# Two transformer blocks on one core: queries copied from PSUM backwards, bias tables used as fetched

**Profiler page.** The page is one execution under the profiler, slowest core; times in us unless marked ns, Lnnn a source line. Parts: engine busy times, 40 slices in busy tenths (PEclk is TensorE's granted clock), DMA queues, the critical chain, the costliest instruction groups (busy, mean ns, idle before and its releaser), DMA issues.

```text
span 2317.9 us, 30751 instructions
## 1 busy us (share of the span) xinstructions
PE 2276.0 (98%) x12474; PEld 1953.8 (84%) x12474; DVE 1753.9 (76%) x2262; ACT 1371.7 (59%) x1793; POOL 75.0 (3%) x93
## 2 busy tenths in 40 slices
PE   8999999999999999999999999999999999999997
PEld 6898888898888999788899888888888888888885
DVE  6876556977454568655666899989999899989997
ACT  4654444654443454444354477777777777777774
POOL 3100001300000000000000000000000000000000
PEclk9999999999999999999999899999999999999998
DMA  7455554645554435555423589999999999999995
GB/s 251 174 189 187 181 203 148 201 164 191 189 180 159 161 128 200 185 196 182 146 106 139 216 337 380 366 357 358 367 366 368 353 364 368 368 349 364 379 357 193
DMA packets 82134, 583.48 MB, mean 252 GB/s; under 512 B 9488, under 2 KB 10816, under 8 KB 12480
## 3 DMA queue, kind: packets, MB, share of 16 engines
q1 hardware_dynamic: 80352, 568.87, 65.9%
q10 hardware_dynamic: 1632, 12.55, 1.9%
HBM read 580.32 MB, written 1.06 MB: 251 GB/s over the span
## 4 chain that ended last, share of the span: by engine, by line
PE 89%; DVE 7%; DMA 2%; ACT 1%; POOL 1%; issue 0%; ACTq 0%; SPq 0%; DVEq 0%
PE bank L459 27%; PE bank L461 27%; PE bank L460 27%; PE bank L456 5%; DVE wl L1486 3%; DMA raw<-in_ws 2%; PE bank L647 2%; PE bank L693 1%; POOL SM L2187 1%; DVE L L1736 1%; DVE X L1585 0%; DVE SM L1518 0%; DVE X L1530 0%; ACT wh L1085 0%; DVE BIAS L1823 0%
## 5 line engine op out<-in xcount | busy, mean ns | idle before, releaser
L1486 DVE TENSOR_TENSOR wl<-raw,wh 128x1024 fp32r<-128x1024 f32 x706 | 832.2, 1227 | 245.6 <-ACT wh L1085 243.3
L1085 ACT ACTIVATE wh<-raw 128x1024 fp32r<-128x1024 f32 x706 | 706.8, 1054 | 351.7 <-PE bank L461 302.0
L459 PE MATMUL bank<-wh,GH 128*128 128x512 f32 x896 | 352.0, 393 | 0.0
L461 PE MATMUL bank<-wh,GL 128*128 128x512 f32 x896 | 349.3, 390 | 0.0
L460 PE MATMUL bank<-wl,GH 128*128 128x512 f32 x896 | 348.9, 389 | 0.0
L1486 DVE TENSOR_TENSOR wl<-spare,wh 128x1024 fp32r<-128x1024 f32 x264 | 309.7, 1221 | 25.7 <-ACT wh L1085 24.9
L1085 ACT ACTIVATE wh<-spare 128x1024 fp32r<-128x1024 f32 x264 | 264.4, 1054 | 63.9 <-PE bank L461 63.8
L459 PE MATMUL bank<-wh,HH 128*128 128x512 f32 (+1 forms) x768 | 289.4, 377 | 10.3 <-DVE HL L1501 6.2
L461 PE MATMUL bank<-wh,HL 128*128 128x512 f32 (+1 forms) x768 | 287.1, 374 | 0.0
L460 PE MATMUL bank<-wl,HH 128*128 128x512 f32 (+1 forms) x768 | 287.0, 374 | 0.0
L459 PE MATMUL bank<-HH,wh 128*128 128x256 f32 x832 | 239.4, 288 | 1.8 <-DVE HL L2025 1.8
(11 more groups left out here) (248 smaller groups left out, 3394.6 us busy)
## 6 DMA issues: line engine op xcount, KB each, us to landing
raw<-in_ws SPq DMA_DIRECT2D x353, 1024.0 KB, 6.4
spare<-in_ws SPq DMA_DIRECT2D x132, 1024.0 KB, 6.8
more<-in_ws SPq DMA_DIRECT2D x48, 1024.0 KB, 4.8
REL<-in_relb ACTq DMA_DIRECT2D x4, 1508.2 KB, 15.2
once<-in_ws SPq DMA_DIRECT2D x4, 1024.0 KB, 9.9
LNB<-in_ln ACTq DMA_DIRECT2D x3, 1024.0 KB, 5.3
LNB<-in_ln ACTq DMA_DIRECT2D x4, 512.0 KB, 4.5
raw<-in_ws SPq DMA_DIRECT2D x2, 816.0 KB, 4.4
```

The costliest lines, as they stand in the source:

```text
L459: T.q.matmul(o, l[0], r[0], start=start, stop=False)
L461: return T.q.matmul(o, l[1], r[0], start=False, stop=stop)
L1085: A.q.activation(sets[c % NSET][0][:, half * i:half * i + half], raws[stream.place[n]][:, half * i:half * i + half], ACT.Copy).then_inc(*h ...
L1486: V.q.tensor_tensor(wl[:, half * i:half * i + half], raw[:, half * i:half * i + half], wh[:, half * i:half * i + half].bitcast(f32), ALU.s ...
```

**Old kernel.**

- median of 3 runs: 2319.77 us (2319.29 to 2320.27)
- the profiled execution: 2319.24 us
- its span, first to last instruction: 2317.9 us
- PE, DVE, ACT busy: 98%, 76%, 59% of the span
- mean granted clock of PE: 0.991

**Task.**

```python
def neighbourhood_attn(q, k, v, rel_bias):            # kind b, layers 0 and 1
    dr_i = row_idx - r[:, None] + B_MAX_ROWS - 1       # key row minus query row
    dc_i = np.clip(col_idx - qcol + B_WIN_C - 1, ...)  # key column minus query column
    bias = jnp.where(valid, rel_bias[:, dr_i, dc_i], NEG)
    scores = jnp.einsum('brjqhd,brjwkhd->bhrjqwk', qg, kb) * (HEAD_DIM ** -0.5) + bias
    p = jax.nn.softmax(scores, axis=-1)
    out = jnp.einsum('bhrjqwk,brjwkhd->brjqhd', p, vb)

def strided_window_attention(q, k, v, rel_bias, window, dilation):   # kind c, layers 2 and 3
    rel = qi + blk - kj                                # distance
    bias = rel_bias[rel_bucket(jnp.maximum(rel, 0) * dilation)]
    logits = jnp.einsum('bnqhd,bnkhd->bnhqk', qb, kb) * (hd ** -0.5) + bias
    ...
```

**Change tried.** Queries are reversed where they are copied out of PSUM, not on PE, and in whole runs of 128. The query fold of layers 0 and 1 becomes a plain transpose, and the query copies of all four layers read their bank backwards. The score rows are then backwards in layers 2 and 3 too, so the table is used as it comes: its transfer goes straight to `BIAS`, which the scores of layer 1 have to be done with, and the flip with its four copies goes. `t_outputs` of layers 2 and 3 read the transposed weights backwards, as those of kind b do already. The two matrices leave the constants, and the two halves of kind b's table change places.

```diff
-NCONST = 1384
+NCONST = 1128
+        def backwards(v):
+            return v.rearrange("p (a n) -> p a n", n=128)[:, :, ::-1]
...
# t_outputs
-                        if backwards:
-                            weights_t = weights_t.rearrange("p (a n) -> p a n", n=64)[:, :, ::-1]
+                        if turned:
+                            weights_t = backwards(weights_t)
...
# t_fold
-                        ins = t_mm(dst, cols, flipped, True, True) if backwards else T.q.transpose(dst, cols, ident)
+                        ins = T.q.transpose(room[:, a:a + 128], src(t)[:, 128 * c:128 * c + 128], ident)
...
-        def t_flip(l, src, j, n, ready):
-            T.wait_ge(*cst_in.at())
-            T.wait_ge(*ready)
-            for c in range(n // 512):
-                room = groups.take(T, "flip", l, c)
-                t_mm(room[:, :], j, src[:, 512 * c:512 * c + 512], True, True).then_inc(*groups.fill("flip", l, c))
...
# t_block_two
-            if l == 2:
-                t_flip(l, GT, CST[:, C_J:C_J + 128], 2048, bias_in.at(2))
...
-            t_outputs(l, "c", 0, 1, v_c, lambda i: out("v", l, i))
+            t_outputs(l, "c", 0, 1, v_c, lambda i: out("v", l, i), True)
...
-        def a_copy(dst, key, n, scale=1.0):
+        def a_copy(dst, key, n, scale=1.0, turned=False):
             A.wait_ge(*full(*key))
-            A.q.activation(dst, groups.bank(*key)[:, 0:n], ACT.Copy, scale=scale).then_inc(*groups.empty(*key))
+            src = groups.bank(*key)[:, 0:n]
+            if turned:
+                dst, src = dst.rearrange("p (a n) -> p a n", n=128), backwards(src)
+            A.q.activation(dst, src, ACT.Copy, scale=scale).then_inc(*groups.empty(*key))
...
# a_bias
-                              bass.AP(relb_d.tensor, (2 * l + i) * 48 * 127, [[1, 64], [1, 47 * 127 + 64]])
+                              bass.AP(relb_d.tensor, (2 * l + 1 - i) * 48 * 127, [[1, 64], [1, 47 * 127 + 64]])
...
# a_block_one, a_block_two (v_block_one and v_block_two alike, on the other halves)
-            a_copy(QT[:, 1536:2048], ("fold", l, "qb", 0), 512, BV[2 * l])
+            a_copy(QT[:, 1536:2048], ("fold", l, "qb", 0), 512, BV[2 * l], True)
...
-            a_copy(QT[:, 0:512], ("q", l, 0), 512, 0.125)
+            a_copy(QT[:, 0:512], ("q", l, 0), 512, 0.125, True)
...
-            if l == 2:
-                for c in (0, 2):
-                    a_copy(BIAS[:, 512 * c:512 * c + 512], ("flip", l, c), 512)
...
# v_block_two
             if l == 2:
-                for c in (1, 3):
-                    v_copy(BIAS[:, 512 * c:512 * c + 512], ("flip", l, c), 512)
-                V.wait_ge(*out("flip", 2, 2))
-                V.wait_ge(*out("flip", 2, 3))
+                V.wait_ge(*bias_in.at(2))
...
# sync_front
-                if n == BASE[2] + 5:
+                if n == BASE[1] + HID + 4:
                     S.wait_ge(*scr_out.at())
-                    for t in range(2):
-                        for h in range(2):
-                            S.wait_ge(*out("dn", 1, t, h))
-                    S.q.dma_start(GT[:, 0:2048].rearrange("p (h k) -> p h k", h=8),
+                    S.wait_ge(*out("sc", 1, "b", 1, 3))
+                    S.q.dma_start(BIAS[:, 0:2048].rearrange("p (h k) -> p h k", h=8),
```

More of the change, by code:

```diff
@@ L97 @@
 ROWV = 4 * 64 + 16 + 16 + 8
-C_ID, C_J, C_JJ, C_ONE, C_TRI, C_MA, C_ROW, C_MB, C_INV, C_IOTA = 0, 128, 256, 384, 512, 640, 1152, 1280, 1344, 1376
+C_ID, C_ONE, C_TRI, C_MA, C_ROW, C_MB, C_INV, C_IOTA = 0, 128, 256, 384, 896, 1024, 1088, 1120
 C_CAUS = C_MA
-NCONST = 1384
+NCONST = 1128
 def constants():
@@ L107, in constants @@
     c[:, C_ID:C_ID + 128] = p == q
-    c[:, C_J:C_J + 128] = p + q == 127
-    c[:, C_JJ:C_JJ + 128] = (p // 64 == q // 64) & (p % 64 + q % 64 == 63)
     c[:, C_ONE:C_ONE + 128] = 1.0
@@ L396, in program @@
         REL = at("REL", 4608, 48 * 127)
-        flipped = CST[:, C_JJ:C_JJ + 128]
+        def backwards(v):
+            return v.rearrange("p (a n) -> p a n", n=128)[:, :, ::-1]
         KD = LB[0]
@@ L706, in t_values, with t_outputs @@
             ins.then_inc(*groups.fill("pv", l, "m", t))
-        def t_outputs(l, a, t, kts, v, ready, backwards=False):
+        def t_outputs(l, a, t, kts, v, ready, turned=False):
             room = groups.take(T, "to", l, a, t)
@@ L731, in t_turn_m, with t_fold @@
             ins.then_inc(*groups.fill("to", l, "m", t))
-        def t_fold(l, name, n, src, ready, backwards=False):
-            if backwards:
-                T.wait_ge(*cst_in.at())
+        def t_fold(l, name, n, src, ready):
             for c2 in range(n // 256):
@@ L742, in t_fold @@
                         a = 256 * (c % 2) + 128 * t
-                        dst, cols = room[:, a:a + 128], src(t)[:, 128 * c:128 * c + 128]
-                        ins = t_mm(dst, cols, flipped, True, True) if backwards else T.q.transpose(dst, cols, ident)
+                        ins = T.q.transpose(room[:, a:a + 128], src(t)[:, 128 * c:128 * c + 128], ident)
                 ins.then_inc(*groups.fill("fold", l, name, c2))
-        def t_flip(l, src, j, n, ready):
-            T.wait_ge(*cst_in.at())
-            T.wait_ge(*ready)
-            for c in range(n // 512):
-                room = groups.take(T, "flip", l, c)
-                t_mm(room[:, :], j, src[:, 512 * c:512 * c + 512], True, True).then_inc(*groups.fill("flip", l, c))
         def t_normed(l):
@@ L789, in t_block_one @@
             t_gate(l, 2)
-            t_fold(l, "qb", 512, lambda t: QBT[t][:, 0:512], lambda t: [hnormed.at(l, "b", 1) if t else first_normed.at(l)], True)
+            t_fold(l, "qb", 512, lambda t: QBT[t][:, 0:512], lambda t: [hnormed.at(l, "b", 1) if t else first_normed.at(l)])
             t_fold(l, "kb", 512, lambda t: QBT[t][:, 512:1024], lambda t: [hnormed.at(l, "b", 1) if t else first_normed.at(l)])
@@ L877, in t_block_two @@
             t_gate(l, 2, (0,))
-            t_outputs(l, "c", 0, 1, v_c, lambda i: out("v", l, i))
+            t_outputs(l, "c", 0, 1, v_c, lambda i: out("v", l, i), True)
             t_turn_p(l, "c", 1, 8, 2, even)
             t_gate(l, 2, (1,))
-            t_outputs(l, "c", 1, 2, v_c, lambda i: out("v", l, i))
+            t_outputs(l, "c", 1, 2, v_c, lambda i: out("v", l, i), True)
             raw = raws[stream.place[s + MLSTM]]
@@ L1488, in v_lo, with v_copy @@
                                       ALU.subtract).then_inc(*lo.mark(n, i))
-        def v_copy(dst, key, n, scale=None):
+        def v_copy(dst, key, n, scale=None, turned=False):
             V.wait_ge(*full(*key))
+            src = groups.bank(*key)[:, 0:n]
+            if turned:
+                dst, src = dst.rearrange("p (a n) -> p a n", n=128), backwards(src)
             if scale is None:
-                V.q.tensor_copy(dst, groups.bank(*key)[:, 0:n]).then_inc(*groups.empty(*key))
+                V.q.tensor_copy(dst, src).then_inc(*groups.empty(*key))
             else:
-                V.q.tensor_scalar(dst, groups.bank(*key)[:, 0:n], scale, None,
-                                  ALU.mult).then_inc(*groups.empty(*key))
+                V.q.tensor_scalar(dst, src, scale, None, ALU.mult).then_inc(*groups.empty(*key))
         def v_rest(dst, src, *key):
@@ L1844, in v_block_one @@
             V.wait_ge(*gain.at("qk", 2 * l))
-            v_copy(QT[:, 2048:2560], ("fold", l, "qb", 1), 512, BV[2 * l])
+            v_copy(QT[:, 2048:2560], ("fold", l, "qb", 1), 512, BV[2 * l], True)
             v_copy(QT[:, 3072:3584], ("fold", l, "kb", 1), 512, BV[2 * l + 1])
@@ L1892, in v_block_two @@
             v_lo(s + Q2 + 3)
-            v_copy(QT[:, 512:1024], ("q", l, 1), 512, 0.125)
+            v_copy(QT[:, 512:1024], ("q", l, 1), 512, 0.125, True)
             v_lo(s + K2 + 2)
```

**Forecast.** The prediction took PE, busy 98% of the span, as the bound. The flip's -3.03 us, all other terms 0, took the runs' median of 2319.77 to 2316.7 us, range 2314.7 to 2319.2.

**Outcome.** Change in run time: -0.13%.

| | median us | range |
|---|---|---|
| before, 20 runs | 2319.59 | 2317.75 to 2321.36 |
| changed kernel, 20 runs | 2316.51 | 2314.78 to 2318.80 |
| forecast | 2316.7 | 2314.7 to 2319.2 |

The ratio is 0.9987 with a 95% interval of 0.9981 to 0.9993: 3.1 us less, between 1.6 and 4.4, where 3.0 was forecast. The profiled execution took 2314.78 us, the shortest of the twenty, with a span of 2313.4.

What follows compares the result with a forecast made beforehand.

Steps and rivals of the forecast that it cites:

- The flip: Layer 2, last key product to next stage: removing the bias flip shortens 4.84 us to layer 3's 1.81, term -3.03 us.
- The fold: Layers 0 and 1: 0.9 us less PE work each, hidden by waiting for ACT's gate 2 copy; term 0.
- no cover: Fold of layers 0 and 1 without the wait for ACT: worth 2 x 0.9 = 1.8 us, 2314.9; chance 0.08.
- Copies that read backwards: ACT and DVE query copies, all four layers: reading with step -1 costs nothing, term 0, bounds 0 to +0.9 us.
- The upper bound of 0.9 us: Fold copies on ACT slowed by a factor of 1.66, 2 x 0.44 us, giving 2317.6; chance beyond it 0.04.
- The bias transfer: Moved to layer 1's feed-forward part: lands in 7.3 us, near 546, ahead of the next weight slot; term 0.
- The clock: Longer transpose stretches in layers 0 and 1 (6.8 and 5.3 us) keep the granted clock at 1.00; term 0.
- the rival at 2318.9 or 2321.0: Clock falls in the longer transpose stretches, 2.15 us a layer: layer 0 alone (chance 0.08) or layers 0 and 1 (0.05).
- The spread: Whole kernel: runs before spread by 1.0 us, used with the copies' bound for the forecast's own range, 2316.2 to 2317.6.

Runs made afterwards that it cites:

- flip_only: Changed kernel with the query fold of layers 0 and 1 left as eight products, so only the layers 2 and 3 part; 2316.30 us, ratio 0.9986.
- fold_only: Kernel before with only the fold of layers 0 and 1, its copies and table changed, the layer 2 flip kept; 2319.83 us, ratio 1.0002.
- gate3_before: Kernel before with PE doing gate 3's products ahead of the attention weights' transposes in layers 0 and 1; 2318.91 us, ratio 1.0001.
- gate3_swap: Changed kernel with gate 3 ahead of the transposes and DVE's copy of kind a's first outputs ahead of gate 5's split; 2315.59 us, ratio 0.9984.
- bias_late: Changed kernel with the table's transfer put back among layer 2's weights, still going straight to its place; 2316.88 us, ratio 0.9989.
- turns_x5: Changed kernel with each of the 16 fold transposes done five times in layers 0 and 1; 2325.30 us, ratio 1.0027.
- after_again: The changed kernel itself, unaltered, run once more on the same chip as the five-times transposes run; 2316.71 us, ratio 0.9986.

**Why the prediction was right.**

- **The flip, -3.03 us.** Right, size and place: 4.84 us became 1.81, `flip_only` gave the whole gain, and doubling the flip cost 3.44 in the rows. Reading layer 3 as layer 2 without a flip gave the number; the flip's busy time, 3.60, would have been too much, since 0.57 us of it is not saved; 0.22 of that is the wait for the key copy, as layer 3 showed.
- **The fold, 0.** Right for this kernel: `fold_only` is at 1.0002, and the last four transposes still start behind ACT's copy of gate 2 (97.22 + 0.57, and 97.85). The bound named for "no cover", 0.9 us a layer, was measured as 0.92. What the prediction had too small is the cover: it spoke of ACT's copy alone. The 0.88 us in layer 0 came up ahead of it, as waiting for DVE. `gate3_before` and `gate3_swap` show two more layers behind it, both DVE's, whose split for gate 5 stood ahead of work that PE needed. "PE's waits up by about 0.9 in each layer" was 0.88 in layer 0 and, listed, 0.47 in layer 1 (0.65 to 1.12), where that execution was 0.24 shorter and the remaining 0.17 shows as no listed wait.
- **Copies that read backwards, 0.** Right: no fold copy takes more than 676 ns on ACT (675 before) or 745 on DVE (746 before), whichever way it reads. The upper bound of 0.9 us was far off.
- **The bias transfer, 0.** Right in effect, with one size missed: it landed after 9.3 us, not 7.3, so that from 536.95 it was done at about 546.3, still ahead of the next slot at 547.39. At its old place (`bias_late`) it took 7.3 us again, and the time is no different.
- **The clock, 0.** Right, and the test went further than the change did. The granted clock was 1.00 through 6.8 us of transposes and waits in the changed kernel and through 8.7 us of transposes in `turns_x5`, so the rival at 2318.9 or 2321.0 did not come. The Trainium skill, page "TensorE: Matmul & The Clock Gate", section "Part 4: PE-mode transpose", says that transposes do not count as PE being busy in the same way; these two stretches do not bear it out.
- **The spread.** The range before was taken as 1.0 us from three runs; twenty runs span 3.6 us before and 4.0 after. The stated range held the median, but single runs come within 0.4 us of either end of it. That the median lies 0.2 us from the forecast is in part luck, as the gain is known only to between 1.6 and 4.4 us; the rows at the flip are the firmer evidence.

**What to carry to other kernels.**

Price an edit at its place: work of PE was worth 3.0 of its 3.6 us where PE went straight on, and nothing where PE next waited for another engine, and a sister layer that lacks the step is the best price list there is. What a hidden edit saves can be had afterwards, by moving ready work ahead of the wait and, on the engine waited for, the awaited work ahead of what has time; waits move on one by one, and here only the removal of the third paid clearly in the kernel's time. Slack is best measured as a distance against a version without waits: the listed waits gave 2.66 of 3.44 us.

**What the runs showed of the hardware.**

**The clock differs between executions of one kernel.** In the layer norm ahead of layer 2's feed-forward part PE waits 1.87 us for DVE, transposes, waits again and goes on with products. In the first profile of the changed kernel the granted clock stays at 1.00 there (2.4 GHz); in that of `after_again`, the same kernel, it falls to 0.50 (1.2 GHz), and the first five passes of the products run at that (935.4 to 937.6). Timeline of the first profile, then of `after_again` (eight transposes and the first pass of the products), then a window of each in the same order:

```profile
932.69 1.32 PE L482 MATMUL bank<-CST,X 128*128 128x128 f32 x8 [1.87 <-DVE X L1521]
934.58 0.47 PE L460 MATMUL bank<-wh,HH 128*128 128x512 f32 x1 [0.57 <-DVE wl L1475]
```

```profile
933.48 1.49 PE L482 MATMUL bank<-CST,X 128*128 128x128 f32 x8 [1.87 <-DVE X L1521]
935.36 0.77 PE L460 MATMUL bank<-wh,HH 128*128 128x512 f32 x1 [0.40 <-DVE wl L1475]
```

```profile
932.60:937.20 4.60, 3.93 (x20) 3.05 (x21) 4.17 (x6) 1.20 (x2) 0.00 (x0) 1.00 0.16 36
```

```profile
933.40:938.00 4.60, 4.12 (x15) 3.00 (x16) 4.15 (x6) 1.19 (x2) 0.00 (x0) 0.63 0.13 18
```

The first pass comes 0.78 us later in `after_again`, the seventh 1.98 us later (936.02 and 938.00). So this one fall cost 1.20 us, of the 2.3 by which the two spans differ (2313.4 and 2315.7). Most of the 0.78 ahead of it is the 0.72 by which the distance in layer 1 differs, where the clock stayed at 1.00. Between the first profiles of the two kernels the start made 0.65 (0.50 or 0.75 over the same 6.7 us, above). In the twenty runs of the changed kernel time and clock go together: the ten with a mean granted clock of 0.991 have a median of 2316.9 us, the eight at 0.992 one of 2315.2. But one run of `gate3_swap`, at 0.942, is only 2.3 us above its median, so the mean clock alone does not give the time. That the clock is the main cause of the 4 us by which runs of one kernel differ was not tested. For a change of 3 us it means that one execution against one other says little: the stretch at the place of the edit took 1.80 or 1.81 us in all nine profiles without the flip, 3.03 less than before, while the two executions first profiled are 4.46 apart.
